# Loading the first weight chunk and x in two equal pieces instead of three

**Trace summary.** How to read it: one execution, slowest core, us unless ns; L and a number is a source line. 1 busy time by engine, 2 the same in 40 slices (tenths; PEclk the granted TensorE clock), 3 DMA queues, 4 the chain that set the end, 5 groups by cost and what they waited for, 6 DMA issues and landing times.

```text
span 1120.1 us, 13375 instructions
## 1 busy us (share of the span) xinstructions
PE 1067.3 (95%) x5301; PEld 476.4 (43%) x5301; DVE 303.2 (27%) x656; ACT 114.1 (10%) x244; POOL 43.1 (4%) x44
## 2 busy tenths in 40 slices
PE   8999999999999999999999999999999999999996
PEld 6888888633333333333333333333333333333332
DVE  4356634322222222222222222222121112222213
ACT  1042520200000000000000000000000000000001
POOL 1105500000000000000000000000000000000000
PEclk9999999999999999999999999999999999999999
DMA  9953369699999999999999999999999999999996
GB/s 357 419 207 135 113 244 389 215 367 430 427 429 429 428 428 429 429 429 428 428 428 429 428 428 429 428 428 427 430 428 429 428 428 428 429 428 428 430 423 276
DMA packets 36071, 436.05 MB, mean 389 GB/s; under 512 B 4464, under 2 KB 4976, under 8 KB 7408
## 3 DMA queue, kind: packets, MB, share of 16 engines
q1 hardware_dynamic: 35040, 434.77, 92.8%
q10 hardware_dynamic: 1008, 0.95, 0.2%
HBM read 434.66 MB, written 1.05 MB: 389 GB/s over the span
## 4 chain that ended last, share of the span: by engine, by line
PE 80%; DMA 13%; DVE 3%; SPq 3%; ACT 1%; another core or an unknown queue 1%; issue 1%; POOL 0%; POOLq 0%; DVEq 0%
PE bank L874 32%; PE bank L937 17%; DMA ring<-in_w 12%; PE bank L847 5%; PE bank L605 5%; PE bank L790 4%; PE bank L796 3%; SPq L368 3%; PE bank L706 2%; PE bank L688 2%; PE bank L549 2%; DVE work L1360 2%; PE bank L601 1%; PE bank L773 1%; PE bank L527 1%; PE bank L653 1%
## 5 line engine op out<-in xcount | busy, mean ns | idle before, releaser
L874 PE MATMUL bank<-ring,work 128*64 128x512 f32 x2046 | 451.0, 593 | 18.2 <-DMA ring<-in_w 18.2
L874 PEld LDWEIGHTS bank<-ring,work 128*64 128x64 f32 x2046 | 147.3, 137 | 300.1 <-issue 272.1
L937 PE MATMUL bank<-ring,work 128*64 128x512 f32 x1024 | 234.1, 599 | 18.0 <-DVE work L1360 17.5
L937 PEld LDWEIGHTS bank<-ring,work 128*64 128x64 f32 x1024 | 67.8, 136 | 141.5 <-issue 115.2
L1350 DVE TENSOR_SCALAR work<-bank 128x512 f32<-128x512 f32 x32 | 22.1, 692 | 387.5 <-PE bank L874 387.5
L1534 ACT ACTIVATE work<-work 128x512 f32<-128x512 f32 x32 | 20.1, 630 | 722.7 <-DVE work L1350 722.7
L847 PE MATMUL bank<-work 64*128 64x512 f32 x256 | 63.6, 615 | 0.9 <-DVE work L1330 0.9
L1276 DVE TENSOR_TENSOR work<-bank,vec 128x256 f32<-128x256 f32 x64 | 24.2, 420 | 134.7 <-PE bank L796 134.3
L790 PE MATMUL bank<-x2n,work 128*64 128x512 f32 x248 | 60.0, 604 | 0.0
L796 PEld LDWEIGHTS bank<-cst,work 128*128 128x128 f32 x316 | 33.4, 140 | 52.6 <-issue 49.5
L605 PE MATMUL bank<-ring 128*128 128x256 f32 x240 | 54.2, 382 | 0.0
(11 more groups left out here) (202 smaller groups left out, 579.1 us busy)
## 6 DMA issues: line engine op xcount, KB each, us to landing
ring<-in_w SPq DMA_DIRECT2D x183, 2048.0 KB, 40.2
ring<-in_w_in SPq DMA_DIRECT2D x16, 1024.0 KB, 23.4
ring<-in_w SPq DMA_DIRECT2D x14, 1024.0 KB, 24.2
ring<-in_w_out SPq DMA_DIRECT2D x4, 1024.0 KB, 4.9
ring<-in_w_up_a SPq DMA_DIRECT2D x2, 1024.0 KB, 9.2
ring<-in_w_up_b SPq DMA_DIRECT2D x2, 1024.0 KB, 5.9
ring<-in_w SPq DMA_DIRECT2D x1, 1792.0 KB, 25.6
ring<-in_na_rpb SPq DMA_DIRECT2D x1, 1536.0 KB, 17.8
```

The source lines that it names most:

```text
L874: last = pe.matmul(bank[CAP * a:CAP * (a + 1), bk, :], kT, held if first and (k, q) == (0, 0) else w, start=False, stop=k == D // P - 1)
L937: last = pe.matmul(bank[CAP * a:CAP * (a + 1), to, :], fT, pairs[:, pair_of(par, c), at + a * 512:at + (a + 1) * 512], start=f == 0, stop= ...
```

**Starting point.**

| what | value |
|---|---|
| time, median of 3 runs | 1122.65 us (1121.92 to 1122.72) |
| the profiled execution's own time | 1122.25 us |
| its span in the profile | 1120.1 us |
| TensorE matmuls busy | 1067.3 us, 95% of the span |
| VectorE, ScalarE busy | 303.2 us, 114.1 us |
| mean granted TensorE clock | 0.999 |
| moved by DMA | 436.05 MB, mean 389 GB/s |
| chain that ended last | PE 80%, DMA 13%, DVE 3%, SPq 3% |

**Task.**

```python
h = rmsnorm(x, norm1_g)                      # x: [256, 1024]
proj = h @ w_in + b_in                       # w_in: [1024, 4352]
qa, ka, va, qb, kb, vb, ga, gb = split(proj)
oa = neighborhood_attention(qa, ka, va, rpb)
ob = sliding_window_gqa(rope(qb), rope(kb), vb, sinks)
x = x + (sigmoid(ga) * (oa @ w_up_a) + sigmoid(gb) * (ob @ w_up_b)) @ w_out
x = x + top4_of_32_experts(rmsnorm(x, norm2_g))   # w1 and w2 of all 32 experts: 12.6 MB each
return rmsnorm(x, final_g)
```

**Modification.** Both `xT` and chunk 0 are cut into two pieces of four row blocks instead of three of 2, 2 and 4. There are four transfers instead of six, in the same order on the same queue (x, weights, x, weights); the semaphores and the count of squares follow. No arithmetic changes.

```diff
-        xT_landed = [sem(f"xT_landed{n}") for n in range(3)]
-        first_landed = [sem(f"first_chunk_landed{n}") for n in range(2)]
+        xT_landed = [sem(f"xT_landed{n}") for n in range(2)]
+        first_landed = sem("first_chunk_landed")
...
-        FIRST = [slice(0, 2), slice(2, 4), slice(4, KD)]
+        FIRST = [slice(0, 4), slice(4, KD)]
...
             for n, ks in enumerate(FIRST):
                 cols = slice(ks.start * CW, ks.stop * CW)
                 sp.dma_start(xT[:, ks, :], xT_in[:, ks, :]).then_inc(xT_landed[n], 16)
-                sp.dma_start(ring[:, SLOTS, cols], w_in[0][:, cols]).then_inc(first_landed[n] if n < 2 else landed[SLOTS], 16)
+                sp.dma_start(ring[:, SLOTS, cols], w_in[0][:, cols]).then_inc(landed[SLOTS] if n else first_landed, 16)
...
                 for n, ks in enumerate(FIRST):
-                    pe.wait_ge(first_landed[n] if n < 2 else landed[SLOTS], 16)
+                    pe.wait_ge(landed[SLOTS] if n else first_landed, 16)
...
-                dve.wait_ge(square_done, 3)
+                dve.wait_ge(square_done, 2)
```

**Outcome.** Change in run time: +0.18%.

The two-piece kernel took 1124.65 us (median of 17 runs, 1122.81 to 1128.81) against 1122.68 us before (17 runs, 1121.75 to 1123.92): a ratio of 1.0018, 95% interval 1.0012 to 1.0025, so about 2.0 us or 0.18% slower. The spread was 6.0 us against 2.2; the 29 runs of the kernel before that were made beside the experiments spread over 4.3 us. The execution that was profiled was the longest of the 17 (1128.81 us, span 1126.6 us, mean granted clock 0.995), so its trace shows more than the median has; the parts have to be told apart.

The account below looks back on a forecast made before the run. The prediction took the first transfers to bound the start and TensorE's chain of waits nearly all the rest. The 1122.65 us before plus 1.2 us of later start gave about 1123.8 us, range 1122.3 to 1125.2.

Parts of the forecast that it names:

- The start would be near 6.6 us, 1.2 us late: Line 527's first matmul waits for the first half chunk, landing near 6.6 us instead of 5.38: 1.2 us later.
- VectorE's blocks are ready in time: At the start, VectorE's four blocks for the first matmuls were expected to be ready in time; no size given.
- Larger pieces save perhaps 0.2 us: In the first transfers, fewer issues and larger rows were said to save perhaps 0.2 us.
- No new gap between the halves: In line 527, the second half lands near 9.7 us, well inside the work on the first half.
- The slow pace lasts some 6 us from the first matmul, or ends at a fixed time: Line 527: 6 us from first matmul loses all 1.2 us; ending near 11.4 us leaves it 0.7 us late.
- A delay at the start reaches the end one for one: TensorE is on the chain nearly throughout and later loads wait for its slots, so all 1.2 us reaches the end.
- Range and chances: Whole kernel: 1122.3 to 1125.2 us; faster by over 0.2% 0.03, within 0.2% 0.84, slower by over 0.2% 0.13.

**Why the prediction was right, and which of its terms was too small.**

The forecast was 1123.8 us, about 1.2 us slower; measured were 1124.65 us, 2.0 us slower (0.18%), inside the range and within 0.2%. The main cause of the outcome is the one it gave: **TensorE's first matmul waits for 512 KB of weights behind 512 KB of x instead of 256 behind 256, and starts 1.45 us later (6.83 instead of 5.38 us), at a place where nothing later made it up.** With the old six transfers and only the first matmul held to the second weight piece of 256 KB, the kernel took 1124.38 us, 1.6 us over before; with x merged and the weights still in three pieces the first matmul was 0.85 us late and the time 1123.62 us, 0.9 us over before; with the first matmul held to the third and last piece of the old transfers, and GpSimd's mask sums moved out of VectorE's way (the clash told below), it took 1127.75 us, 5.2 us over, where the profiled start was 4.6 us late. The later the first matmul, the later the end, about one for one. The intervals are wide beside these sizes (0.1 to 2.1 us for the run at 0.9), so the slope is rough.

The one profiled execution of the two-piece kernel was the longest, and its lag of 6.5 us at the end adds up from more than the start: 1.45 the start, 0.2 a longer line 527 (chunk 0's matmuls), 1.5 the clash, 2.5 a dip of the granted clock, and 0.8 behind the router stage. How the 2.0 us between the medians divide is not shown, as only one execution of each kernel was traced.

Point by point:

- *The start would be near 6.6 us, 1.2 us late.* The term was too small: 6.83 in the two-piece kernel, 6.81 to 6.97 in the other three that waited for that much. The prediction took the landing of the second small weight piece from the listed 4.4 us. That is the median of two transfers, the first of which took 4.2 us and the second 4.6, so the piece was there near 6.7. Held to that piece, with the old transfers, TensorE started at 6.97 us, in an execution in which it took 4.8.
- *VectorE's blocks are ready in time.* Right, but nearer than it looks. They also wait for the norm's gains, a transfer of 25 KB that landed at 4.71 us before and near 5.5 us beside 512 KB pieces of x. The first block was ready at about 5.1 before and 5.8 after, 0.3 and 1.0 us ahead of the weights that set the start.
- *Larger pieces save perhaps 0.2 us.* This was said but is not in the sum, and no run shows it: the first half chunk in one piece landed at 6.8 us, the second small piece of before near 6.7.
- *No new gap between the halves.* Right: line 527's 32 matmuls ran without one, in 10.21 us. The second half's weights landed near 9.4 us (9.7 was predicted), while TensorE still worked on the first half.
- *The slow pace lasts some 6 us from the first matmul, or ends at a fixed time.* The first holds, with a wide spread. The 32 matmuls took 8.79 to 10.21 us in eight profiled executions, begun at 5.38 to 11.15 us; begun at 11.15 us, they still took 9.90, where an end at a fixed time near 11.4 us would have left some 7.9. The trace before shows two paces, 0.43 us a matmul (about 14 in the first 6 us) and 0.22 (about 18 in the last 4). This factor of two fits the two levels of TensorE's clock, 1.2 and 2.4 GHz, though it is not shown to be the clock: the column of the granted clock reads 1.00 there. The Trainium skill, page "TensorE: Matmul & The Clock Gate", Part 1, says that the array starts at half clock, that the time until it warms up doesn't depend on the number of matmuls, and that it varies from run to run. The paces agree, and so does the spread, with 1.4 us between the shortest and the longest line 527.
- *A delay at the start reaches the end one for one.* So it did about, though TensorE is not on the chain of waits quite as nearly throughout as the prediction says (80% of the span before, and DMA 13%). But the prediction missed that the delay makes two other engines meet. A delay of TensorE moves VectorE's scaling of `hT` (L1033), which hangs on TensorE's sums, but not GpSimd's mask sums (L488), which hang on a DMA that lands near 24.3 us. Before, the one ended at 24.52 and the other began at 24.40 us. After, they overlap, L1033's operations take 1.48 instead of 0.68 us, and TensorE's lag grows by 1.5 us in the profiled execution. In two other traces with a first matmul at 6.8 to 7.0 us and the mask sums in place it cost 0.7 us. With the first matmul held to the third piece, moving the mask sums behind the scaling won 2.09 us (1129.84 against 1127.75 us; 1.59 us by the two traces). The Trainium skill, page "GPSIMD Engine Reference", section 1 Specifications, says that GpSimd shares its SBUF interfaces with VectorE and contends with VectorE instructions that have two SBUF inputs; L1033 is one (it reads `ring` and `work`), and the trace agrees. In the two-piece kernel itself, however, taking the clash away left the median at 1124.65 us. How much it costs goes by where chunk 0 ends: no slowed scaling with the end at 15.87 us (x alone merged), 0.7 us at 16.6, 1.5 us at 17.04. What it adds to the median of the two-piece kernel stays open: the three traces with a first matmul at 6.8 us or later and the mask sums in place have 0.7, 0.7 and 1.5 us of it, the runs without it show no gain, and both kernels scatter by 2 us and more.
- *Range and chances.* The median lay inside; single runs up to 1128.81 us did not. Four of the 17 had a mean granted clock of 0.995 (1125.25 to 1128.81 us), the other 13, at 0.998 or 0.999, have a median of 1124.07 us, 1.4 us over the median before. That is the size of the late start, but the clash and the pace of line 527 are in it too. In the profiled one the clock stood at 0.50 for some 7 us in the router stage and cost 2.5 us.

What stays open is why that dip comes. One trace has it; elsewhere only a mean clock of 0.995 or 0.996 points to it. That was so in 2 of the 38 runs of the kernel before that were made beside the experiments, in 4 of 17 of the two-piece kernel, in 4 of 11 of the same with the mask sums moved behind the scaling, in 2 of 11 with x alone merged, in 1 of 7 of the two-piece kernel with extra matmuls in two idle stretches of the router stage, in none of 11 with the first matmul held to the second piece, and with it held to the third in none of 5 and, mask sums moved, in 1 of 5. A later arrival in the router stage may make it likelier, but these counts do not show it, and the extra matmuls could not have kept the clock up in the one trace that has the dip: it fell more than 2 us before the first of those stretches, with TensorE at work. Also open are some 0.9 us that the profiled executions differ by in the stage that is bound by the experts' transfers: the two-piece kernel with the mask sums moved was 0.3 us late at the first expert's matmuls and 1.2 us at the end. The kernel with x alone merged, where the mask sums stay in place, has 0.4 and 1.3 us, so the move is not the reason.

**What to carry to other kernels.**

Where the first compute waits for the first transfers, their landing is on the critical path, here about one for one: count the bytes queued ahead of the first usable operand, weights and activations together, and look at which small operand (here the gains) lands beside them. Smaller first pieces were worth their two more issues here. After any shift of one engine, look at what the others start by something that did not shift (a DMA, here): two stages that just missed each other may now meet. Of two transfers listed with one median, the later one may take longer than it says (4.6 against 4.4 us here), so list them one by one.

**What the runs showed of the hardware.**

- A VectorE TENSOR_TENSOR with two SBUF inputs (128x512 float32) took 0.68 us alone and 1.48 us (median) while GpSimd ran TENSOR_TENSOR on 128x384; GpSimd's own went from at most 1.05 to as much as 1.44 us.
- TensorE's slow first pace spread the same 32 matmuls from 8.79 to 10.21 us between executions, whatever the time of their start (5.38 to 11.15 us).
- The granted clock can fall to 0.50 while TensorE works: it did near 214.4 us in one execution, with TensorE busy but for 0.1 us since 210, 1.4 us behind 12 one-column matmuls. It came back near 221.2 us, and 16 matmuls of 256 columns took 3.67 instead of 1.95 us meanwhile.
- A 25 KB transfer on ScalarE's queue was there at 4.61 to 4.90 us beside small first pieces of x on SyncE's queue (four profiled executions) and at 5.47 to 5.72 us beside 512 KB ones (four), though it was issued at 0.72 or 0.73 us in each.
